# The step from the first feed-forward to the mLSTM: last squares summed by TensorE in halves, gate rows in four column groups, gate steps over both directions at once

### What is the reference?

```python
def _rms(x, g):
    y = x * lax.rsqrt(jnp.mean(x * x, axis=-1, keepdims=True) + EPS)
    return y * g

x = x + 0.5 * ml[:, 2] * _swiglu(_modulate(_rms(x, ffn1_norm), ml[:, 0], ml[:, 1]), ...)
h = h + 0.5 * mc[2] * _swiglu(_modulate(_rms(h, ffn1_norm), mc[0], mc[1]), ...)
xl = _modulate(_rms(x, mix_norm), ml[:, 3], ml[:, 4])
xc = _modulate(_rms(h, mix_norm), mc[3], mc[4])
seg_l = _split_proj(xl @ w_in + b_in)      # q, k, v, o, ig, fg, ...
seg_c = _split_proj(xc @ w_in + b_in)

# mLSTM, per head and direction, in chunks (the state of the context starts the scan of the latent tokens)
lf = jax.nn.log_sigmoid(fg)
b = jnp.cumsum(lf, axis=-1)
dlog = jnp.where(mask, b[..., :, None] - b[..., None, :] + ic[..., None, :], -jnp.inf)
m_t = jnp.maximum(b + m[..., None], jnp.max(dlog, axis=-1))
...
```

### What was edited?

VectorE's last step is now by halves: the last tile's update and square are made for the latent tokens, then for the context, and the square isn't added to the sum; TensorE adds it, as a second product into the bank of each half (banks 4 and 7). ScalarE's table for Ln and Exp is loaded ahead of the feed-forward's last strips. The 32 gate columns are loaded as one block, and their products go into four column groups, tile k into group k mod 4, so that each partition group holds a part of the sum; ScalarE copies the bank out (GR), and two products with a 0/1 matrix (FOLD) add the four parts and place the rows of both directions at partitions 0 and 32. The products of the latent half stay where they were, with 9 filler products ahead of them in place of 13; those of the context half now follow the first projection, and the 0/1 products stand in the middle of the second. TensorE waits for UP just ahead of the 0/1 products and no longer ahead of the first projection. The gate steps on ScalarE and VectorE go over partitions 0 to 39 at once, except the scans.

```diff
             def square_sum():
+                halves = [(b, slice(c * SEQ, (c + 1) * SEQ)) for c, b in enumerate(STAT_BANKS)]
+                eng.wait_ge(S.x2_ready, p.next(S.x2_ready))
+                for b, cc in halves:
+                    take(b)
+                    mm(bank[b][:, cc], mean_d[:, :], SQ[:, 0, cc], start=True, stop=False)
+                for b, cc in halves:
+                    eng.wait_ge(S.x2_ready, p.next(S.x2_ready))
+                    mm(bank[b][:, cc], mean_d[:, :], SQ[:, 1, cc], start=False, stop=True).then_inc(S.stat, p.inc(S.stat))
...
-            eng.wait_ge(S.land[3], p.next(S.land[3], 64))
-            take(5)
-            keep_busy(bank[5][:, 0:P], 13)
-            for c in range(2):
+            def gate_parts(c):
                 cc = slice(c * SEQ, (c + 1) * SEQ)
                 for k in range(KD):
                     eng.wait_ge(S.u, p.next(S.u))
-                    last = mm(bank[5][0:104, cc], W[3][:, k, 0:104], U[:, k, cc], start=k == 0, stop=k == KD - 1, skip_group_check=True)
-            last.then_inc(S.done[3], p.inc(S.done[3]))
-            eng.wait_ge(S.up, p.next(S.up, KD))
+                    g = 32 * (k % 4)
+                    last = mm(bank[5][g:g + 32, cc], W[3][:, k, 0:32], U[:, k, cc], start=k < 4, stop=k >= 4, skip_group_check=True)
+                return last
+            eng.wait_ge(S.land[3], p.next(S.land[3], 16))
+            take(5)
+            keep_busy(bank[5][:, 0:P], 9)
+            gate_parts(0)
...
-            def align():
+            def fold():
                 eng.wait_ge(S.gf, p.next(S.gf))
-                take(6)
-                for d in range(2):
-                    r = slice(64 + 32 * d, 64 + 32 * d + HEADS)
-                    last = mm(bank[6][32 * d:32 * d + HEADS, :], ident[r, r], GF[r, :], start=True, stop=True,
-                              skip_group_check=True)
-                last.then_inc(S.gf_full, p.inc(S.gf_full))
+                eng.wait_ge(S.up, p.next(S.up, KD))
+                for g in (1, 0):
+                    take(6 + g)
+                    mm(bank[6 + g][0:40, :], FOLD[:, g, 0:40], GR[:, :], start=True, stop=True,
+                       skip_group_check=True).then_inc(S.gf_full, p.inc(S.gf_full))
...
                 group(bank[0][:, 0:SEQ], [(W[0][:, k, 0:P], U[:, k, 0:SEQ]) for k in range(KD)])
                 if first:
-                    align()
-                group(bank[0][:, SEQ:2 * SEQ], [(W[0][:, k, P:2 * P], U[:, k, 0:SEQ]) for k in range(KD)])
+                    gate_parts(1).then_inc(S.done[3], p.inc(S.done[3]))
+                for k in range(KD):
+                    if first and k == 4:
+                        fold()
+                    mm(bank[0][:, SEQ:2 * SEQ], W[0][:, k, P:2 * P], U[:, k, 0:SEQ], start=k == 0, stop=k == KD - 1, skip_group_check=True)
...
# ScalarE
-                tables(LOG_EXP)
-                eng.wait_ge(S.stat, p.next(S.stat))
                 for c in range(n // SEQ):
                     cc = slice(c * SEQ, (c + 1) * SEQ)
-                    act(LNT[:, cc], bank[4][:, cc], ACT.Ln, bias=eps_rms[:, 0:1]).then_inc(S.order_act, p.inc(S.order_act))
+                    eng.wait_ge(S.stat, p.next(S.stat))
+                    act(LNT[:, cc], bank[STAT_BANKS[c]][:, cc], ACT.Ln, bias=eps_rms[:, 0:1]).then_inc(S.order_act, p.inc(S.order_act))
...
+            act(GR[:, :], bank[5][:, :], ACT.Copy).then_inc(S.gf, p.inc(S.gf))
...
+            act(GT_[both, :], bank[7][both, :], ACT.Abs, bias=P2[both, B_IF + 1:B_IF + 2]).then_inc(S.gate_in, p.inc(S.gate_in))
+            act(GT_[both, :], GT_[both, :], ACT.Exp, scale=-1.0).then_inc(S.order_act, p.inc(S.order_act))
+            act(GT_[both, :], GT_[both, :], ACT.Ln, bias=1.0).then_inc(S.gate_in, p.inc(S.gate_in))
...
# VectorE, the last tile of the feed-forward
+                            if extra and 2 * u + t == KD - 1:
+                                tt(SQ[:, 1, c * SEQ:(c + 1) * SEQ], H2[:, KD - 1, c * SEQ:(c + 1) * SEQ],
+                                   H2[:, KD - 1, c * SEQ:(c + 1) * SEQ], ALU.mult).then_inc(S.x2_ready, p.inc(S.x2_ready))
...
# VectorE, ahead of the copies of U into UP
+            eng.memset(FOLD[:, :, :], 0.0).then_inc(S.order_dve, p.inc(S.order_dve))
+            eng.tensor_copy(FOLD[:, :, :].rearrange("p g (d j) -> p g d j", d=2)[:, :, :, 0:HEADS],
+                            SEL[:, :].rearrange("p (g d j) -> p g d j", g=2, d=2)).then_inc(S.order_dve, p.inc(S.order_dve))
```

More of the change, by code:

```diff
@@ L178, in __init__ @@
         self.sqc = new("sqc")
-        self.cstat = new("cstat")
-        self.rsx = new("rsx")
         self.uc = new("uc")
@@ L276, in first_and_second_block @@
         mean_g = sb("mean_g", [P, P])
-        SEL = sb("SEL", [P, 8])
+        SEL = sb("SEL", [P, 32])
         eps_rms = sb("eps_rms", [P, 1])
@@ L392, in first_and_second_block @@
         GI, GF, GT_ = cut(2 * SEQ), cut(2 * SEQ), cut(2 * SEQ)
+        GR = cut(2 * SEQ)
+        FOLD = cut(2, 64)
         GB = cut(2 * SEQ)
@@ L456, in first_and_second_block @@
         CHAIN = ((0, 1, 7), (2, 3, 4))
+        STAT_BANKS = (4, 7)
         def token_halves(v):
@@ L679, in _ @@
             eng.wait_ge(S.done[3], p.next(S.done[3]))
-            for g in range(2):
-                for d in range(2):
-                    eng.dma_start(W[3][:, 0:KD, 64 * g + 32 * d:64 * g + 32 * d + 8],
-                                  strip(w_mix, M_IF + 16 * g + 8 * d, n=8)).then_inc(S.land[3], p.inc(S.land[3], 16))
-            eng.wait_ge(S.x2_ready, p.next(S.x2_ready))
+            eng.dma_start(W[3][:, 0:KD, 0:32], strip(w_mix, M_IF, n=32)).then_inc(S.land[3], p.inc(S.land[3], 16))
+            eng.wait_ge(S.x2_ready, p.next(S.x2_ready, 3))
             for dst, c, n in ((KB, M_K, 512), (VB, M_V, D), (OB, M_O, D)):
@@ L964, in parameters2 @@
                     for d in range(2):
-                        row = 64 * g + 32 * d
+                        row = 32 * d
                         last = mm(bank[b][row:row + 8, B_IF + g:B_IF + g + 1],
@@ L1169, in _ @@
                     if l and n == 1:
-                        mean_square(SEQ, 5, S.sqc, S.cstat, SQC)
+                        mean_square(SEQ, 5, S.sqc, S.stat, SQC)
                 output_square()
@@ L1176, in u2, with square_sum @@
                 return U[:, kk, :]
-            def square_sum(n):
-                stat(SQ, n, True, 1, ready=S.x2_ready)
+            def square_sum():
+                halves = [(b, slice(c * SEQ, (c + 1) * SEQ)) for c, b in enumerate(STAT_BANKS)]
[6 more added lines that the diff above has]
+                    mm(bank[b][:, cc], mean_d[:, :], SQ[:, 1, cc], start=False, stop=True).then_inc(S.stat, p.inc(S.stat))
             def both_halves():
@@ L1275, in _ @@
             ffn(u2, 2 * SEQ, lambda g: 3 if g else 1, ada)
-            square_sum(2 * SEQ)
+            square_sum()
             def group(o, pairs, bias=None):
@@ L2111, in _ @@
                     if l and n == 1:
-                        rstd(5, SEQ, RSX, S.rsx, full=S.cstat)
+                        rstd(5, SEQ, RSX, S.rs)
                     if l and n == 2:
@@ L2142, in norm @@
             def norm(n, i_norm, shift):
-                tables(LOG_EXP)
-                eng.wait_ge(S.stat, p.next(S.stat))
+                if n == SEQ:
+                    tables(LOG_EXP)
                 for c in range(n // SEQ):
                     cc = slice(c * SEQ, (c + 1) * SEQ)
-                    act(LNT[:, cc], bank[4][:, cc], ACT.Ln, bias=eps_rms[:, 0:1]).then_inc(S.order_act, p.inc(S.order_act))
+                    eng.wait_ge(S.stat, p.next(S.stat))
+                    act(LNT[:, cc], bank[STAT_BANKS[c]][:, cc], ACT.Ln, bias=eps_rms[:, 0:1]).then_inc(S.order_act, p.inc(S.order_act))
                     eng.wait_ge(S.order_act, p.now(S.order_act))
+                    eng.sem_inc(S.free[STAT_BANKS[c]], 1)
                     act(RS[:, cc], LNT[:, cc], ACT.Exp, scale=-0.5).then_inc(S.rs, p.inc(S.rs))
                     eng.wait_ge(S.rs, p.now(S.rs))
-                eng.sem_inc(S.free[4], 1)
                 for c in range(n // SEQ):
@@ L2196, in ffn @@
                         extra(g - 1)
-                if not extra:
-                    tables(LOG_EXP)
+                tables(LOG_EXP)
                 for u in range(4):
@@ L2237, in _ @@
             p.meet("gates")
-            rows = [slice(32 * d, 32 * d + HEADS) for d in range(2)]
-            far = [slice(64 + 32 * d, 64 + 32 * d + HEADS) for d in range(2)]
+            both = slice(0, 40)
             eng.wait_ge(S.done[3], p.next(S.done[3]))
[L2241 to L2245, removed]
@@ L2246, in _ @@
-            ins.then_inc(S.order_act, p.inc(S.order_act))
-            eng.wait_ge(S.order_act, p.now(S.order_act))
+            act(GR[:, :], bank[5][:, :], ACT.Copy).then_inc(S.gf, p.inc(S.gf))
+            eng.wait_ge(S.gf, p.now(S.gf))
             eng.sem_inc(S.free[5], 1)
```

(81 more changed lines are left out.)

### What does the profiler show before the change?

The page is one execution under the profiler, slowest core; times in us unless marked ns, Lnnn a source line. Parts: engine busy times, 40 slices in busy tenths (PEclk is TensorE's granted clock), DMA queues, the critical chain, the costliest instruction groups (busy, mean ns, idle before and its releaser), DMA issues.

```text
span 1996.0 us, 31211 instructions
## 1 busy us (share of the span) xinstructions
PE 1963.8 (98%) x12471; PEld 1762.7 (88%) x12471; DVE 1243.8 (62%) x2520; ACT 566.4 (28%) x1366; POOL 217.6 (11%) x267
## 2 busy tenths in 40 slices
PE   8999999999999999999999999999999999999998
PEld 7878999977799998888888878887888889989998
DVE  5425886572388966899668555343356656766664
ACT  3343332234433322111110032222343333132212
POOL 6110430312023200000000001001222100000000
PEclk9999999999999999999999999999999999999999
DMA  6354555344454543555553644322222224545552
GB/s 196 109 181 141 167 163 168 97 149 139 144 169 160 168 138 106 169 169 169 169 184 101 195 117 145 101 85 85 64 85 64 64 85 128 170 146 171 170 174 80
DMA packets 274873, 273.60 MB, mean 137 GB/s; under 512 B 11022, under 2 KB 272378, under 8 KB 274730
## 3 DMA queue, kind: packets, MB, share of 16 engines
q1 hardware_dynamic: 272920, 267.65, 42.0%
q0 software_dynamic: 1216, 3.32, 0.6%
q10 hardware_dynamic: 594, 0.65, 0.1%
HBM read 270.38 MB, written 1.08 MB: 136 GB/s over the span
## 4 chain that ended last, share of the span: by engine, by line
PE 92%; DVE 5%; ACT 1%; issue 1%; DMA 1%; DVEq 0%; SPq 0%; ACTq 0%
PE bank L808 50%; PE bank L1282 11%; PE bank L786 8%; PE bank L1463 5%; PE bank L937 3%; PE bank L1512 2%; PE bank L1563 1%; PE bank L1002 1%; PE bank L1052 1%; PE bank L1447 1%; PE bank L1525 1%; PE bank L1011 1%; PE bank L1193 1%; PE bank L1199 1%; DVE arena L2873 1%
## 5 line engine op out<-in xcount | busy, mean ns | idle before, releaser
L808 PE MATMUL bank<-arena,SQ 128*128 128x136 f32 (+2 forms) x2176 | 341.5, 308 | 0.4 <-ACT arena L1878 0.4
L808 PEld LDWEIGHTS bank<-arena,SQ 128*128 128x128 f32 x2176 | 307.1, 191 | 17.5 <-ACT arena L1878 0.6
L808 PE MATMUL bank<-arena,W 128*128 128x136 f32 (+2 forms) x1824 | 272.6, 301 | 2.7 <-issue 2.1
L808 PEld LDWEIGHTS bank<-arena,W 128*128 128x128 f32 x1824 | 247.7, 191 | 15.3 <-issue 4.1
L1878 ACT ACTIVATE H<-bank 128x128 f32<-128x128 f32 (+1 forms) x260 | 82.1, 316 | 537.0 <-PE bank L808 537.0
L808 PE MATMUL bank<-U,W 128*128 128x136 f32 (+2 forms) x1296 | 194.6, 303 | 0.0
L808 PEld LDWEIGHTS bank<-U,W 128*128 128x128 f32 x1296 | 176.5, 191 | 10.9 <-issue 2.9
L786 PE MATMUL bank<-U,W 128*128 128x272 f32 (+1 forms) x576 | 133.1, 392 | 1.2 <-ACT U L2157 0.7
L2974 DVE SCALAR_TENSOR_TENSOR W<-W,CC 128x256 f32<-128x256 f32 x280 | 128.3, 483 | 7.0
L786 PEld LDWEIGHTS bank<-U,W 128*128 128x128 f32 x576 | 109.0, 190 | 24.4 <-issue 2.3
L808 PE MATMUL bank<-arena 128*128 128x136 f32 (+1 forms) x1024 | 124.1, 278 | 0.0
(11 more groups left out here) (445 smaller groups left out, 3076.5 us busy)
## 6 DMA issues: line engine op xcount, KB each, us to landing
W<-in_ffn_w_up_dram SPq DMA_DIRECT2D x44, 1024.0 KB, 5.1
W<-in_ffn_w_in_dram SPq DMA_DIRECT2D x44, 1024.0 KB, 5.1
W<-in_ada_w_dram SPq DMA_DIRECT2D x36, 1024.0 KB, 7.4
W<-in_mix_w_in_dram SPq DMA_DIRECT2D x36, 1024.0 KB, 5.3
W<-in_w_in_dram SPq DMA_DIRECT2D x22, 1024.0 KB, 5.3
W<-in_ffn_w_down_dram SPq DMA_DIRECT2D x16, 1408.0 KB, 6.4
W<-in_ffn_w_out_dram SPq DMA_DIRECT2D x16, 1408.0 KB, 6.2
W<-in_w_out_dram SPq DMA_DIRECT2D x8, 1024.0 KB, 8.3
```

The costliest lines, as they stand in the source:

```text
L808: last = mm(o, a(k), b[:, k], start=not adds and k == 0, stop=k == kt - 1, skip_group_check=True)
```

### What were the times without the change?

| | before |
|---|---|
| median of 3 runs | 1999.43 us (1999.33 to 2000.45) |
| span of the profiled execution | 1996.0 us |
| TensorE matmul busy | 1963.8 us (98%) |
| VectorE busy | 1243.8 us (62%) |
| ScalarE busy | 566.4 us (28%) |
| chain that ended last | PE 92%, DVE 5%, ACT 1%, issue 1%, DMA 1% |

### Faster or slower?

New time over old: 1.0022, so close to no change.

The changed kernel takes 2003.23 us (median), the kernel before 1999.12 beside it: ratio 1.0022, 95% interval 1.0015 to 1.0028, from 18 runs of each (the 1999.43 of the table above is the median of three of them). It is slower by about 4 us; the profiled spans are 1999.2 and 1996.0 us.

A forecast was written before the change was run, and what follows sets the result against it. TensorE was taken to set the pace, its first mLSTM product waiting for the first weight strip. Terms -0.7 + 0.9 + 0.8 = +1.0 us gave 2000.5, plus a little for the clock: 2000.8, range 1997.0 to 2004.0.

The forecast's parts named there:

- likeliest case: Whole kernel: time within 0.2% of the kernel before, chance 0.74; the point forecast was 2000.8 us.
- the weights' landing sets the start of the first projection: mLSTM's first product: waits for the first weight strip, whose loads follow the last square; it moves up by about 0.7 us.
- the gate products of the context half, put behind the projection, cost 0.92 us: After the first projection on TensorE: 16 passes of 0.23 us, four side by side, add 0.92 us.
- the 0/1 products cost 0.8 us more than `align`: Second projection on TensorE: four passes of 512 columns one after another, about 1.84 us in place of 1.03.
- the shorter gate chain on VectorE and ScalarE stays off the path: Gate steps before the gate columns are turned: TensorE does not wait for them again, so shortening them gains nothing.
- a clock that may fall: TensorE's clock: a little added to the summed 2000.5 us, giving 2000.8.
- the strongest way to a loss: Before the strip lands: TensorE idles some 5 us, its clock halves, products run twice as long; about 2004.5 us; slower 0.18.
- The other three terms: First projection's start, context half's gate products, 0/1 products: -0.7 + 0.9 + 0.8 = +1.0 us.
- The idle time of some 5 us: TensorE before the first weight strip lands: with fewer filler products it idles some 5 us, in the strongest loss case.

### Why was the prediction right, and which term was too small?

The prediction was 2000.8 us, within 1997.0 to 2004.0, a small loss; the measured time is 2003.23, slower by 0.22%. The direction and the range held. The size did not: 2000.8 is 1.4 us above the 1999.43 that was known then, and the measured loss is 4.1 us. The likeliest case named, a change within 0.2%, had a chance of 0.74; the median lies just outside it, and its interval (0.15% to 0.28%) leaves open on which side of 0.2% it belongs.

**The main cause.** TensorE runs out of work before the weights of the first projection land. It then stands still for 5.59 us, its granted clock falls to 0.50 (1.2 GHz), and the first 16 passes of the projection take 6.11 us where they took 3.62: +2.49 us. With filler products in that wait and nothing else changed, the 16 passes took 3.65 us at clock 1.00, and the kernel 2000.58 us. With the two loads of those weights queued ahead of the biases, the wait and the slow passes both went, and the kernel took 1992.81 us, 0.3% less than the kernel before. What opened the wait is above all the new place of the context half's gate products, behind the projection: with them put back ahead of it the wait was 2.24 us, and 1.17 in the kernel before. That they are shorter in column groups did little there (all 32 passes took 6.60 us, 7.07 before); the rest is the norm, which came forward by more than the weights did. The other part of the loss, 1.00 + 1.08 us, is gate work that now stands behind the weights' landing; the earlier start gave 0.80 back. Together that is +3.77 us.

**That the weights' landing sets the start of the first projection, not the norm: right.** The loads are released by the last square and queued behind the biases. The first projection starts 10.54 us behind the issue of the last bias load in the kernel before (1181.41 to 1191.95) and 10.72 us in the changed one (1179.41 to 1190.13). With the halved norm alone the copies of U ended 1.44 us earlier and the projection started only 0.83 us earlier. The term was -0.7 and measured -0.80. The Trainium skill, page "DMA: Bandwidth & Descriptors", section "Queues, rings and completion order", says that each DMA engine consumes the descriptors of a ring in order; the two distances above agree with that.

**That the gate products of the context half, put behind the projection, cost 0.92 us: right.** They measured 1.00 us for 16 passes, where 16 passes of the projection, also over 256 columns each, took 3.62 us, so the four column groups do run side by side. But the passes of the latent half stretch over 3.41 us all the same, since they wait for U tile by tile (one pair of passes every 0.40 us); the groups save next to nothing there, as 32 passes had filled 7.07 us before.

**That the 0/1 products cost 0.8 us more than `align`: the right term, a little small.** The second projection with them takes 5.60 us, 4.52 before: +1.08. From start to start the four passes of 512 columns take 1.84 us, just as estimated, and `align` took 0.96: +0.88. The other 0.20 us are in the projection's own 16 passes, 3.76 us in two halves around the 0/1 products and 3.56 in one piece before; why was not tried.

**That the shorter gate chain on VectorE and ScalarE stays off the path: right.** Its last exponential ended 39.36 us into the stretch before (1215.61 - 1176.25) and 36.08 us in the changed kernel (1211.31 - 1175.23). That is 3.28 us gained, and TensorE came to the gate columns only at 1220.32, from its own products.

**The term that was mis-sized: the clock.** The prediction put 0.3 us for a clock that may fall ("a little") into the likeliest case, and the fall itself only into the strongest way to a loss, at 2004.5 and with a chance of at most 0.18. The fall is what the trace shows, at +2.49 us. The other three terms sum to -0.80 + 1.00 + 1.08 = +1.28 us, forecast +1.0. The idle time of some 5 us had been seen rightly (5.59); its price had been left out of the sum. In part it is luck that the range held: the loss by the clock, as the prediction priced it, made 2004.5 us, above the range. It cost less because the clock was back at 1.00 some 5 us into the slow passes, before the last of them, and the gate products behind them took 1.00 us at the full clock.

The Trainium skill, page "TensorE: Matmul & The Clock Gate", section "HAM oscillation — how this bites in real kernels", describes this very sequence, a wait for a DMA after which the next products start at the lower clock; the trace agrees, with 0.59 granted over the 6.11 us behind the wait and 1.00 behind the 0.83 us of waiting that filler products left.

### What carries over to other kernels?

Products that seem slow or out of place may be what fills a wait for a load. Before moving or shortening them, find what the next product waits for, and put that load ahead in its queue first: the same change was worth +4 us with the weights behind 1792 KB of biases and -6 us with them in front, while the kernel before with only the loads moved took 1998.57 and 1999.72 us in two single runs, no gain that can be told. If the load can't be moved, filler products over the wait give back the clock (2.46 us of the slow passes here), but not the wait.

### What did the runs show of the hardware that was not expected?

- The clock fell behind shorter waits, too. With all gate products ahead of the weights, a wait of 2.24 us, behind products that came in pairs, one every 0.40 us as U was written, was followed by 0.67 of the clock over the next 5.25 us. The clock was 1.00 through that wait and fell to 0.50 only 1.2 us behind it, while products ran. Waits of 1.42 us (with the halved norm alone) and 1.17 us (in the kernel before) left it at 1.00.
- The same wait may or may not lower the clock. In the kernel before with the weights loaded early, the clock fell in the 1.80 us in which TensorE waits for the last square (the product behind it took 2.04 us), in both of two runs; in the profile of the kernel before, the same wait of 1.81 us left it at 1.00 (the product took 1.10 us). What decides it was not tried, and the two kernels differ in their loads.
